# Cached key scores made among the projection tiles and kept, value pages by fours, the softmax one request ahead

## What was changed

- The MoBA query and key tiles come first in the projection and the value tiles last. From the ninth tile on, each half tile is followed by the scores of one group of four key pages, so that 16 tiles carry all 32 groups.
- VectorE reads each request's finished scores out of PSUM, sums them by page and keeps them scaled and biased on chip for all 8 requests.
- The request stage has only the GLA tiles, the softmax of one request and, among its steps, the four value groups of the request before. Value pages use the former key ring, four at a time. All its loops are unrolled.
- The score of the new tokens against themselves is a step of its own. The last transposes stand among the last value groups.
- Near the end of the kernel the last expert rows of the decode tokens stand behind later tiles of the embedding gate (ROWS_AFTER, rows behind each of its 16 tiles), and one gated tile moves ahead of a coefficient step (not shown).

```diff
-QG, KG, RG, VG, VM, QM, KM = 0, 4, 8, 16, 24, 32, 40
+QG, KG, RG, VG, QM, KM, VM = 0, 4, 8, 16, 24, 32, 40
...
-ROWS_AFTER = (0, 0, 0, 0, 0, 0, 0, 0, 3, 3, 3, 3, 3, 3, 3, 3)
+ROWS_AFTER = (0, 0, 0, 0, 0, 0, 0, 0, 0, 0, 3, 5, 5, 5, 5, 5)
...
-        vring = ([wring[:, SLOTS - 1, j * 1024:(j + 1) * 1024] for j in range(2)] + [states[:, j, :] for j in (1, 2)] +
-                 [vnat[:, t, 0:1024] for t in range(3)] + [subk[:, :, :].rearrange("p h k -> p (h k)")])
+        kept = ([vnat[:, t, i * 512:(i + 1) * 512] for t in range(3) for i in range(2)] +
+                [subk[:, :, :].rearrange("p h k -> p (h k)")[:, i * 512:(i + 1) * 512] for i in range(2)])
...
+        vpage = [kflat[:, r * 1024:(r + 1) * 1024] for r in range(8)]
+        psums = st[:, 848:848 + DB * (NPG // 4)]
...
+            def k_pages(group, ring):
+                for pg in range(4):
+                    page = sp.value_load(pages[0:1, bass.ds(group * 4 + pg, 1)], min_val=0, max_val=n_pages - 1)
+                    sp.dma_start(kring[:, ring * 4 + pg, :, :].rearrange("p h k -> p (h k)"),
+                                 A["kT"][bass.ds(page, 1), :, :].rearrange("a p c -> p (a c)")).then_inc(k_in[ring], 16)
+            def v_pages(group):
+                if group < 2:
+                    sp.wait_ge(k_free, DB * NG - 1 + group)
+                else:
+                    sp.wait_ge(v_free, group - 1)
+                for pg in range(4):
+                    page = sp.value_load(pages[0:1, group * 4 + pg:group * 4 + pg + 1], min_val=0, max_val=n_pages - 1)
+                    sp.dma_start(vpage[(group % 2) * 4 + pg],
+                                 A["v"][bass.ds(page, 1), :, :].rearrange("a p c -> p (a c)")).then_inc(v_in[group % 2], 16)
             def gla_weights(b, j):
                 sp.wait_ge(gproj_free, b * GT3 + j + 1)
                 sp.dma_start(wring[:, j, 0:WT], A["w_in"][bass.ds(b * GT3 + j, 1), :, :]
                              .rearrange("a p w -> p (a w)")).then_inc(gproj_in[j], 16)
-            with sp.Fori(1, NMO // SLOTS) as i:
-                for k in range(SLOTS):
-                    sp.wait_ge(w_slots_free, i * SLOTS + k + 1)
-                    sp.dma_start(wring[:, k, 0:WT], A["w_in"][bass.ds(i * SLOTS + k + NIN - NMO, 1), :, :]
-                                 .rearrange("a p w -> p (a w)")).then_inc(w_in[k], 16)
+            def moba_weights(i, k):
+                sp.wait_ge(w_slots_free, i * SLOTS + k + 1)
+                sp.dma_start(wring[:, k, 0:WT], A["w_in"][bass.ds(i * SLOTS + k + NIN - NMO, 1), :, :]
+                             .rearrange("a p w -> p (a w)")).then_inc(w_in[k], 16)
+            for k in range(SLOTS):
+                moba_weights(1, k)
             sp.wait_ge(const_in, 16 * NCONST)
-            k_pages(0, 0, 1)
+            sp.wait_ge(z_done, 1)
+            k_pages(0, 0)
+            k_pages(1, 1)
+            for k in range(SLOTS):
+                moba_weights(2, k)
             sp.wait_ge(sums_done, 1)
             for dst, src in ((sbias, "sbias"), (sown, "sown"), (rows, "rows"), (torows, "torows"), (alike, "alike")):
                 sp.dma_start(dst, A[src]).then_inc(attn_in, 16)
+            with sp.Fori(2, NMO // SLOTS - 1) as i:
+                for k in range(SLOTS):
+                    for c in range(2):
+                        if c:
+                            moba_weights(i + 1, k)
+                        sp.wait_ge(k_free, i * 8 + (2 * k + c - 15))
+                        k_pages(i * 8 + (2 * k + c - 14), c)
+            for k in range(SLOTS):
+                for c in range(2):
+                    if c and k < GT3:
+                        sp.wait_ge(w_slots_free, NMO + k + 1)
+                        gla_weights(0, k)
+                    if k < SLOTS - 1:
+                        sp.wait_ge(k_free, 24 + 2 * k + c + 1)
+                        k_pages(24 + 2 * k + c + 2, c)
+                    else:
+                        v_pages(c)
             for j in range(GT3):
-                sp.wait_ge(w_slots_free, NMO + j + 1)
-                gla_weights(0, j)
-            sp.wait_ge(w_slots_free, NMO + SLOTS)
-            k_pages(0, 2, 3)
+                gla_weights(1, j)
             sp.wait_ge(vt_out, 6)
             for t, (lo, n) in enumerate(TT):
                 sp.dma_start(O["v_new"][lo:lo + n, :], vnat[0:n, t, 1024:2048]).then_inc(kv_stored, 16)
             sp.dma_start(O["k_new"], proj[:, KM:KM + MH, :]).then_inc(kv_stored, 16)
-            k_pages(1, 0, 1, 2)
...
+            for b in range(DB):
+                v_pages(4 * b + 2)
+                if b + 2 < DB:
+                    gla_weights(b + 2, 0)
+                v_pages(4 * b + 3)
+                if b + 1 < DB:
+                    v_pages(4 * b + 4)
+                if b + 2 < DB:
+                    gla_weights(b + 2, 1)
+                if b + 1 < DB:
+                    v_pages(4 * b + 5)
+                if b + 2 < DB:
+                    gla_weights(b + 2, 2)
...
-            with act.Fori(0, DB) as b:
-                gla_out(b, 0)
+            def probabilities(b):
                 act.wait_ge(sc_out, b + 1)
-                act.activation(sprob, sprob, ACT.Exp, bias=small[:, 16:17], accum_out=small[:, 17:18]).then_inc(sx_done, 1)
+                act.activation(kept[b], kept[b], ACT.Exp, bias=small[:, 16:17], accum_out=small[:, 17:18]).then_inc(sx_done, 1)
                 act.activation(sownp, sownp, ACT.Exp, bias=small[0:TS, 16:17], accum_out=small[0:TS, 19:20]).then_inc(sx_done, 1)
-                gla_out(b, 1)
+            def probabilities_out(b):
                 act.wait_ge(pT_mm, b + 1)
                 act.activation(sprobT, ps[:, 4, :], ACT.Copy).then_inc(pT_out, 1)
                 act.activation(sownT, ps[0:TS, 5, 0:TS], ACT.Copy).then_inc(pT_out, 1)
-                gla_out(b, 2)
+            def attended_out(b):
                 act.wait_ge(pv_done, b + 1)
                 act.wait_ge(rden_done, b + 1)
                 act.activation(so[:, 0:512], ps[:, 6, :], ACT.Copy, scale=small[:, 18:19]).then_inc(so_out, 1)
                 act.activation(so[:, 512:1024], ps[:, 7, :], ACT.Copy, scale=small[:, 18:19]).then_inc(so_out, 1)
-            values_out(0)
+            for b in range(DB):
+                gla_out(b, 0)
+                gla_out(b, 1)
+                probabilities(b)
+                if b:
+                    attended_out(b - 1)
+                probabilities_out(b)
+                gla_out(b, 2)
+            for m in range(6, 10):
+                value_out(m)
+            attended_out(DB - 1)
+            for m in range(10, 12):
+                value_out(m)
...
-            with pe.Fori(1, NMO // SLOTS) as i:
-                tiles(i, 0, aT)
...
+            tiles(1, 0, aT)
+            def pages_scores(b, g, bank):
                 if g == 0:
                     pe.wait_ge(qp_done, b + 1)
-                pe.wait_ge(k_in[g % 2], (b * 2 + g // 2 + 1) * 64)
+                    pe.wait_ge(kept_in, b + 1)
+                pe.wait_ge(k_in[g % 2], (b * 2 + (g // 2 + 1)) * 64)
                 for h in range(MH):
                     for j in range(4):
-                        mm = pe.matmul(ps[j * TS:(j + 1) * TS, 0, g * PAGE:(g + 1) * PAGE], qpad[:, h * TS:(h + 1) * TS],
+                        mm = pe.matmul(ps[j * TS:(j + 1) * TS, bank, g * PAGE:(g + 1) * PAGE], qpad[:, h * TS:(h + 1) * TS],
                                        kring[:, (g % 2) * 4 + j, h, :], start=(h == 0), stop=(h == MH - 1), tile_position=(0, j * TS))
                 mm.then_inc(k_free, 1)
-                if g == NG - 1:
-                    for h in range(MH):
-                        mm = pe.matmul(ps[0:TS, 1, 0:TS], qpad[:, h * TS:(h + 1) * TS], proj[:, KM + h, T:N], start=(h == 0), stop=(h == MH - 1))
-                    mm.then_inc(qk_done, 1)
+            def half_tile(i, k, half):
+                if not half:
+                    pe.wait_ge(w_in[k], (i + 1) * 16)
+                    pe.wait_ge(banks_free, i * SLOTS + k + 1)
+                for kt in range(KT // 2 * half, KT // 2 * (1 + half)):
+                    mm = pe.matmul(ps[:, k, 0:N], wring[:, k, kt * P:(kt + 1) * P], aT[:, kt, :], start=(kt == 0), stop=(kt == KT - 1))
+                if half:
+                    mm.then_inc(w_slots_free, 1)
+            pe.wait_ge(gate_out, GH)
+            with pe.Fori(2, NMO // SLOTS) as i:
+                for k in range(SLOTS):
+                    for half in range(2):
+                        half_tile(i, k, half)
+                        pages_scores(i * 2 + (k // 2 - 4), 2 * (k % 2) + half, 4 + k // 2)
+            def turn_value(m):
+                t, q = (m % 6) // 2, m % 2
+                lo, n = TT[t]
+                if m >= 4:
+                    pe.wait_ge(vt_out, m - 3)
+                for f in range(4):
+                    mm = pe.transpose(ps[0:n, vbank[m], f * P:(f + 1) * P], proj[:, (VM if m < 6 else VG) + 4 * q + f, lo:lo + n], ident[:, :])
```

(173 more changed lines are left out.)

55 lines of the change are left out of this document (3 added, 52 removed).

## The computation

```python
qg, kg, vg, rg, zg, qm, km, vm = jnp.split(a @ w_in, points, axis=-1)   # 288 tokens x 2048, by 2048 x 6144
...
def moba_sample(q, k, v, cache_k, cache_v, page_table):       # 8 requests, 4 queries, 8 heads of 128
    # past: 2048 rows = 16 pages of 128 rows of K and V for each request, found by page_table
    means = page_sums[page_table[:, :nbf * ppb]].reshape(DB, nbf, ppb, H, dh).sum(axis=2) / MOBA_BLOCK
    idx, valid = moba_select(qh, means, nbf)                  # the best 3 of 8 blocks of 256 rows
    ...
    s_own = q @ own_k * scale - slopes * dist_own             # the 4 new tokens
    s_sel = q @ sel_k * scale - slopes * dist_sel             # the selected cached rows
    p = softmax(concatenate([s_sel, s_own]))
    return p_sel @ sel_v + p_own @ own_v
```

## The kernel as it stood

| what | measured |
|---|---|
| median of three runs | 2556.48 us |
| profiled execution, its own time and its span | 2551.35 us, 2549.7 us |
| TensorE busy over the span | 2089.0 us (82%) |
| mean granted TensorE clock | 0.946 |
| key page transfers, value page transfers | 128 and 128 of 512 KB |
| w_in tile transfers | 48 of 1024 KB |
| TensorE busy at line 888, 24 tiles | 202.2 us |
| TensorE busy at line 841, 32 key groups | 68.5 us |
| TensorE busy at line 917, head products of 8 requests | 17.2 us |
| TensorE busy at line 909, new tokens' values of 8 requests | 15.2 us |
| TensorE busy at line 846, new tokens' scores of 8 requests | 6.1 us |

### Profiler output for the unedited kernel

One profiled execution on the slowest core, in us unless ns is written; L12 is line 12 of the kernel. 1 busy time (PEld: TensorE's weight loads), 2 busy tenths in 40 slices (PEclk: granted clock), 3 DMA queues, 4 the chain that ended last, 5 costly groups with the idle time before them and its releaser, 6 DMA issues.

```text
span 2549.7 us, 28024 instructions
## 1 busy us (share of the span) xinstructions
PE 2089.0 (82%) x9920; PEld 1208.3 (47%) x9920; DVE 1139.9 (45%) x2224; ACT 380.2 (15%) x781; POOL 798.9 (31%) x598
## 2 busy tenths in 40 slices
PE   8997899989888999777777777777777777789796
PEld 6775566555567777423222222223223332236664
DVE  4000000110066315876766767664755655434702
ACT  2000001000153001211111111111111111111211
POOL 0000000000000002655555556454644554444421
PEclk9998899998866999999999999999999999999897
DMA  5357899987511335999999999999999999999997
GB/s 203 132 190 278 343 356 361 365 343 281 220 72 67 136 132 202 420 422 421 421 421 421 421 421 421 422 420 410 412 421 421 421 421 421 420 386 389 422 361 280
DMA packets 141209, 860.49 MB, mean 337 GB/s; under 512 B 16465, under 2 KB 17170, under 8 KB 54962
## 3 DMA queue, kind: packets, MB, share of 16 engines
q0 software_dynamic: 85248, 612.41, 58.3%
q1 hardware_dynamic: 55282, 244.40, 25.0%
q10 hardware_dynamic: 576, 2.36, 0.2%
HBM read 849.67 MB, written 9.44 MB: 337 GB/s over the span
## 4 chain that ended last, share of the span: by engine, by line
DMA 38%; PE 37%; issue 6%; DVE 6%; POOL 5%; ACT 4%; SPq 3%; POOLq 0%; ACTq 0%; DVEq 0%
DMA aT<-in_vt,big 16%; DMA wring<-in_vt,big 10%; PE ps L789 10%; PE ps L1182 8%; PE ps L888 6%; DMA big<-in_vt,big 6%; POOL big L499 4%; DVE big L1560 2%; DMA big<-in_u,big 2%; PE ps L841 2%; PE ps L904 2%; PE ps L1207 2%; PE ps L1063 1%; DMA subk<-in_v 1%; SPq L357 1%
## 5 line engine op out<-in xcount | busy, mean ns | idle before, releaser
L1560 DVE CUSTOM_DVE_ANT_0 big<-big 128x2048 f32<-128x2048 f32 x288 | 660.2, 2292 | 227.4 <-DMA big<-in_u,big 196.6
L499 POOL DMA_INDIRECT big<-in_u,big x288 | 436.4, 1515 | 402.4 <-DVE big L1542 174.7
L1182 PE MATMUL ps<-wring 128*128 128x512 f32 x816 | 381.3, 612 | 120.8 <-DMA wring<-in_vt,big 120.8
L1182 PE MATMUL ps<-aT,wring 128*128 128x512 f32 x816 | 376.1, 604 | 120.4 <-DMA aT<-in_vt,big 120.4
L1182 PEld LDWEIGHTS ps<-wring 128*128 128x128 f32 x816 | 150.3, 193 | 348.2 <-issue 202.4
L1182 PEld LDWEIGHTS ps<-aT,wring 128*128 128x128 f32 x816 | 148.4, 191 | 344.2 <-issue 188.4
L1182 PE MATMUL ps<-big,wring 128*128 128x512 f32 x416 | 194.3, 610 | 71.4 <-DMA big<-in_vt,big 71.4
L712 ACT ACTIVATE wring<-ident,big 128x128 f32<-128x128 f32 x256 | 101.8, 400 | 938.7 <-PE ps L1182 938.7
L469 POOL DMA_DIRECT2D big<-in_s x8 | 4.5, 570 | 715.5 <-PE ps L917 695.1
L507 POOL DMA_INDIRECT aT<-in_vt,big x114 | 146.1, 1282 | 193.5 <-PE ps L1182 148.6
L888 PE MATMUL ps<-aT,wring 128*128 128x288 f32 x768 | 202.2, 418 | 1.4 <-ACT big L577 1.4
(11 more groups left out here) (313 smaller groups left out, 2105.6 us busy)
## 6 DMA issues: line engine op xcount, KB each, us to landing
big<-in_kT SPq DMA_DIRECT2D x128, 512.0 KB, 6.1
wring<-in_w_in SPq DMA_DIRECT2D x48, 1024.0 KB, 5.7
big<-in_v SPq DMA_DIRECT2D x48, 512.0 KB, 6.6
wring<-in_v SPq DMA_DIRECT2D x32, 512.0 KB, 5.5
states<-in_v SPq DMA_DIRECT2D x32, 512.0 KB, 5.6
wring<-in_w_out SPq DMA_DIRECT2D x16, 1024.0 KB, 4.8
big<-in_w_ple SPq DMA_DIRECT2D x9, 1024.0 KB, 15.9
subk<-in_v SPq DMA_DIRECT2D x16, 512.0 KB, 7.0
```

The lines of the kernel that those rows point to most:

```text
L499: pool.indirect_dma_start(uring[j % UR], None, A["u"], bass.IndirectOffsetOnAxis(ap=eidx[:, j:j + 1], axis=0)).then_inc(u_in[j % UR], 16)
L1182: mm = pe.matmul(ps[:, 4 * t + c, :], diag[:, j % 4, :], vring2[j % VR][:, c * 512:(c + 1) * 512], start=(j % P == 0), stop=(j % P == P - ...
L1560: dve.tensor_tensor_reduce(prod, uring[j % UR], cnat[:, tile_of(j), :], 1.0, 0.0, ALU.mult, ALU.add, hid[:, j:j + 1]).then_inc(u_read, 1)
```

## On the chip

Run time went down by 3.2%.

The changed kernel takes 2476.02 us, the median of four runs (2474.94 to 2480.74), against 2557.45 us for the kernel before on the same chip. The ratio is 0.968, with a 95% interval of 0.966 to 0.971: faster by 3.2%, 81 us. The profiled execution took 2480.74 us, its span 2479.1 us.

What follows compares the result with a forecast made beforehand. DMA was to bind the projection slots (218 us, to 299 us), TensorE with small waits the requests (339 us); the stage ends at 638 us instead of 699 us, 60 us earlier, giving 2496 us, range 2468 to 2530 us.

Steps and rivals of the forecast that it cites:

- The keys fill idle DMA time of the projection stage, at 6.8 us a slot: Last 16 projection tiles: 32 slots of half tile and key group, DMA-bound at 6.8 us each, 218 us in all.
- the division of 371 GB/s by a share of 0.96: Projection slots: request-stage rate and DMA share, used for a rate of 386 GB/s, so 2.5 MB take 6.8 us.
- A request then costs 40 us: Request stage after the change: 38.5 us of TensorE, 31 us of DMA, with small waits 40 us a request.
- The first request, without values: Start of the changed request stage: 32 us for the first request, ahead of seven at 40 us.
- The softmax answers of VectorE: Changed request stage: hidden, since a half tile or a value group stands between the softmax steps.
- 45 us of work for TensorE: Request stage before: half tiles, key groups, value groups and small products, 45 us of a 56.0 us period.
- DMA near full, at 52 us: Request stage before: a request's 19 MB need about 52 us of the 56.0 us period.
- The stage ends 60 us earlier, at 638 us: End of the request stage: 299 us plus 339 us, about 638 us instead of 699 us.
- Nothing for the moved expert rows: Near the kernel's end: no gain counted for the moved expert rows, for lack of a profile row.
- The way to the other side, SyncE's serial reads holding a slot at 8.8 us: Projection slots: serial reads and two key groups in flight hold 8.8 us or more, 2560 us; slower had chance 0.05.

## Afterwards

### Why the prediction was right, and what it missed

The main cause of the gain: the period of a request fell from 56.0 us to 41.0 us, because the 8 MB of keys and their scores left it and, together with that, its four value groups were spread among the softmax steps of the next request, in groups of four pages. Of the 15 us, 7.5 us are key scores that moved into the projection stage, 5.6 us are value products that now run faster, and 2.0 us are idle time of TensorE. Neither part gives the gain alone. With the keys moved but the values still in a burst behind their own softmax the period was 50 to 52 us and the kernel took 2557.0 us, no gain, although this run kept the moves near the end of the kernel, worth some 8 us. With the values spread but the keys left in the request stage, and without those moves, it was 52.4 us and 2520.2 us; the stage behind the requests then began 42.5 us earlier than before. With all of it the period is 41.0 us, that stage begins 66.5 us earlier, and the kernel takes 2476.0 us, against 2557.5 us before.

1. *The keys fill idle DMA time of the projection stage, at 6.8 us a slot.* Right in kind: the slots are bound by transfers, 412 GB/s at a DMA share of 1.02, and leaving out SyncE's page reads changed nothing (12.73 us for two slots either way). The size was 6.4 us, not 6.8 us, and the stage 208 us, not 218 us. The step that failed was the division of 371 GB/s by a share of 0.96: in that stretch the rate did not follow the share (five us at a share of 1.00 moved 363 GB/s, five others at 1.03 moved 416 GB/s), while the slots held 412 GB/s for 120 us. The Trainium skill, page "HBM Reference", section "Specifications (TRN2)", says that a core that streams alone measures about 425 GB/s, well above its share when two cores stream; the trace agrees, with 412 GB/s here and 421 GB/s in the expert stage.

2. *A request then costs 40 us.* Right: 41.0 us in the period shown and 41.7 us in the mean of six. In the one shown TensorE is idle 2.4 us, at a granted clock of 1.00. The first request, without values, took 33 us where 32 us were forecast. The softmax answers of VectorE were hidden, as forecast: TensorE waited 1.8 us for value pages and 0.6 us for ScalarE's copy of the bank, and not for VectorE.

3. *What bound the request stage before.* The prediction counted 45 us of work for TensorE in a period of 56 us, called the rest mostly waiting for value pages, and put DMA near full, at 52 us. That was too simple. Of the 11 us only 4.4 us were idle time; 5.6 us were value products that took 13.4 us instead of 7.7 us. With half of the key bytes left out of the kernel before the period stayed at 55.2 us, and with its page reads left out it stayed at 54.9 us; in both the granted clock was 1.00 over the period, and the value products took 11.3 us. So 3.6 us were the work by twos on pages that landed late, and some 2.0 us the clock, which was 0.59 of full speed in the five us around the end of a wait of 3.5 us. What held the period was the order: behind each softmax only the first eight value pages were there, and the rest came behind twelve serial issues of 1.17 us each, or 6 MB, which takes as long. The prediction had the loss in its sum (56 us against 45 us of work) and so got the gain right, but in part by luck: it forecast both changes together and did not say that moving the keys alone would bring none of it.

4. *The stage ends 60 us earlier, at 638 us.* It was 66.5 us: the next stage starts at 634.8 us against 701.3 us. That the end was met within 3 us is luck in part, since two errors offset each other: the slots ended at 288.7 us, 10 us ahead of the forecast, and the request stage behind them took 346 us, 7 us more than forecast, with 41.7 us a request instead of 40 us.

5. *Nothing for the moved expert rows.* This term was mis-sized. With those moves undone and all else kept the kernel took 2484.0 us, 8 us more, which is likely and not sure (the two intervals overlap). Together with 66.5 us this makes 74.5 us of 81.4 us; the remaining 7 us are within what single runs of one kernel differ (2553.5 to 2563.4 us before), and the two traces, only 70.6 us apart, show no third part. The prediction of 2496 us was 20 us too high: some 6 us of it from the stage, 8 us from the end, and the rest from this spread.

6. *The way to the other side, SyncE's serial reads holding a slot at 8.8 us* (a figure that the prediction did not work out from a row). Not in the slots: there a group's four reads and issues take 4.3 us in a slot of 6.4 us. It was real in the other place, the burst, where the issues stood in line with the wait: with the keys moved and the burst kept, the chain runs through 8.4 us of issues and 6.2 us of landing in each period.

Where the scores of four key pages share the array, the Trainium skill, page "TensorEngine Tiling (Array Packing)", section "When to Use Tiling", gives a factor of four for 32 stationary columns. The trace agrees: 32 products of 128 columns take 1.88 us, 59 ns each, while full-array products of 288 columns took 485 ns, which is 216 ns for 128 columns, a factor of 3.7. Value products reach it too when their pages are there (8 of 512 columns in 1.86 us), but not when they come by twos: then 4 of them take 1.91 us, at the same full clock.

### What to carry to other kernels

Look at the stretch in which the engine waits, not at the shares of a period: in this one DMA and TensorE both looked over 90% busy, and of 56 us TensorE lost some 10 us to a burst that the ring could not prefetch, more than half of that as busy time. Compare the busy time of the same instructions between two kernels, and not only the idle time. Try each part of a combined change alone; here moving bytes out of the stage freed bandwidth that the burst could not use and took away work that had filled the wait, and spreading the burst ran into the bandwidth that the keys still took. For a full queue take the rate from a stretch that is full throughout, and not an average rate divided by its busy share. Where products share the array by column strips, order them so that all strips have work at once.

### What was not expected of the hardware

- Issue time and landing time of queued transfers traded one for one while the queue was full: in the changed kernel with the page reads of the keys left out, issuing a key group fell by 2.6 us (4.3 to 1.7 us) and its landing rose by 2.6 us (6.3 to 8.9 us) at the same 412 GB/s. In the burst of the kernel before, with the page reads left out, the last issue came 6.5 us sooner behind the first value products (9.5 us instead of 16.0 us), and its landing rose by 5.4 us, from 5.7 us to 11.0 us. A short chain of issues on the critical path does not show that issuing is the limit.
- Time lost by waiting shows partly as busy time. Around the end of a wait of 3.5 us on TensorE the granted clock was 0.59 over five us and 0.73 over the next five, in the period shown; in the next period, with a wait of 3.4 us, it was 0.79 and 0.87. Single records of value products took up to 1061 ns there instead of 592 ns. This is the smaller part of the 5.6 us, 2.0 us.
- The larger part, 3.6 us, is array sharing lost by late operands: four value products on two column strips took as long as eight on four (1.91 us and 1.86 us) at a granted clock of 1.00. The change orders them by four pages, so that a group starts only with work for all four strips.
